# Sample attention of a hybrid decoder step: keys and values awaited apart, the softmax in PSUM, the values in two halves

## The diff under test

The keys' and the values' transfers count on semaphores of their own, and the scores wait only for the keys; the values are awaited ahead of the products that read them. Keys and values are issued ahead of the sinks, and the sinks come in two transfers of 64 rows rather than eight of 16. For that the 64 rows of a sequence are reordered from (key head, group member, token) to (group member, key head, token). The exponentials are written to the PSUM banks of the scores (`SE`), a step earlier; the row sums read PSUM, and the normalised probabilities go from there to `SM`. The transposes move ahead of unit 5, and the products with the values are halved: the first two key heads ahead of unit 6, the other two ahead of unit 7.

```diff
+        SE = ps[:, 2:4, 0:2 * (WIN + NS)]
 ...
+            head_sinks = bc(vecs[0, VEC["sink"][0]:VEC["sink"][1]], 1, DS)
 ...
             sp.wait_ge(d_split, PG)
             sp.wait_ge(u_stored, 32)
-            s0 = VEC["ssink"][0]
+            sp.wait_ge(q_rope, 2)
+            sp.dma_start(KC[:, :, :, 0:WIN], kcT).then_inc(keys_cached, 16)
+            sp.dma_start(VC, vc).then_inc(values_cached, 16)
             for odd in range(2):
-                for g in range(KVH):
-                    r = 64 * odd + 16 * g
-                    own_sink = vecs[:, s0 + g:s0 + g + 1].rearrange("(m r) o -> m r o", m=QG)[:, 0:DS]
-                    sp.dma_start(SS[r:r + 16, 0:1], own_sink, allow_slow_non_contiguous=True).then_inc(sinks_in, 16)
-            sp.wait_ge(q_rope, 2)
-            sp.dma_start(KC[:, :, :, 0:WIN], kcT).then_inc(caches_in, 16)
-            sp.dma_start(VC, vc).then_inc(caches_in, 16)
+                sp.dma_start(SS[64 * odd:64 * odd + 64, 0:1], head_sinks, allow_slow_non_contiguous=True)\
+                    .then_inc(sinks_in, 16)
             stream(w_in, 24, 28, first=24)
 ...
+                if j == 4:
+                    act.wait_ge(s_sm, 2)
+                    act.activation(SE, SM.rearrange("p (a c) n -> p a (c n)", a=2), ACT.Exp).then_inc(s_exp, 1)
+                    act.activation(SX[:, 1, 0:4], SX[:, 1, 0:4], ACT.Exp).then_inc(s_exp, 1)
                 if j == 5:
-                    act.wait_ge(s_sm, 2)
-                    act.activation(SM, SM, ACT.Exp).then_inc(s_exp, 1)
-                    act.activation(SX[:, 1, 0:4], SX[:, 1, 0:4], ACT.Exp).then_inc(s_exp, 1)
-                if j == 6:
                     act.wait_ge(s_pt, 1)
                     act.activation(CS, TB.rearrange("p (a b) -> p a b", a=4), ACT.Copy).then_inc(s_ptc, 1)
 ...
-                    ve.tensor_copy(QD[r, half, :, 16 * g:16 * g + 16].rearrange("p b (m i) -> p m b i", m=QG),
+                    ve.tensor_copy(QD[r, half].rearrange("p b (m n) -> p m b n", m=QG)[:, :, :, DS * g:DS * g + DS],
                                    qp[r, half, :, SEQ:T].rearrange("p m (b i) -> p m b i", b=DB))
 ...
-            cached = ps[:, 2:4, 0:2 * (WIN + NS)].rearrange("p a (c n) -> p a c n", c=2)
+            cached = SE.rearrange("p a (c n) -> p a c n", c=2)
 ...
-            ve.wait_ge(sinks_in, 16 * 2 * KVH)
+            ve.wait_ge(sinks_in, 32)
             softmax(SM, WIN + NS, bc(SS[:, 0], 1, 4), slice(0, 4), s_sm)
-            divide(SM, WIN + NS, slice(0, 4), s_exp, 2, s_prob)
+            ve.wait_ge(s_exp, 2)
+            sx = [SX[:, n, 0:4].rearrange("p (a c) -> p a c", a=2) for n in range(4)]
+            link(ve.tensor_reduce(sx[2], cached, AX_X, ALU.add))
+            link(ve.tensor_tensor(sx[2], sx[2], sx[1], ALU.add))
+            link(ve.reciprocal(sx[3], sx[2]))
+            ve.tensor_tensor(SM.rearrange("p (a c) n -> p a c n", a=2), cached, bc(sx[3], 3, WIN + NS), ALU.mult)\
+                .then_inc(s_prob, 1)
 ...
                 if j == 3:
                     pe.wait_ge(q_side, 1)
-                    pe.wait_ge(caches_in, 32)
+                    pe.wait_ge(keys_cached, 16)
 ...
-                if j == 6:
+                if j == 5:
                     pe.wait_ge(s_prob, 1)
 ...
-                if j == 7:
-                    pe.wait_ge(s_ptc, 2)
-                    pe.wait_ge(v_copied, 2)
+                if j in (6, 7):
+                    if j == 6:
+                        pe.wait_ge(s_ptc, 2)
+                        pe.wait_ge(v_copied, 2)
+                        pe.wait_ge(values_cached, 16)
                     pn = SM[0:NS].rearrange("p a b -> p (a b)")[:, 0:4 * P]
-                    pn, pc = (t.rearrange("p (b g m i) -> p b g m i", b=DB, g=KVH, m=QG)
+                    pn, pc = (t.rearrange("p (b m g i) -> p b g m i", b=DB, g=KVH, m=QG)
                               for t in (pn, CS.rearrange("p a n -> p (a n)")))
-                    for two in range(2):
-                        outs = [OB[64 * odd:64 * odd + 64, P * two:P * two + P].rearrange(
-                            "p (m b i) -> p b m i", m=QG, b=DB) for odd in range(2)]
+                    two = j - 6
+                    outs = [OB[64 * odd:64 * odd + 64, P * two:P * two + P].rearrange(
+                        "p (m b i) -> p b m i", m=QG, b=DB) for odd in range(2)]
+                    for odd in range(2):
+                        g = 2 * two + odd
+                        pe.matmul(outs[odd], VS[0:NS, HD * g:HD * g + HD], pn[:, :, g], start=True, stop=False)
+                    for b in range(DB):
                         for odd in range(2):
                             g = 2 * two + odd
-                            pe.matmul(outs[odd], VS[0:NS, HD * g:HD * g + HD], pn[:, :, g], start=True, stop=False)
-                        for b in range(DB):
-                            for odd in range(2):
-                                g = 2 * two + odd
-                                last = pe.matmul(outs[odd][:, b], VC[:, b, HD * g:HD * g + HD], pc[:, b, g],
-                                                 start=False, stop=(b == DB - 1))
-                    last.then_inc(s_pv, 1)
+                            last = pe.matmul(outs[odd][:, b], VC[:, b, HD * g:HD * g + HD], pc[:, b, g],
+                                             start=False, stop=(b == DB - 1))
+                    if j == 7:
+                        last.then_inc(s_pv, 1)
                 gate_unit(0, j)
```

More of the change, by code:

```diff
@@ L320, in layer @@
         x_hi, x_lo = sem("x_hi_ready"), sem("x_lo_ready")
-        consts_in, caches_in, sinks_in, state_in, keys_in, x_again = (
-            sem(n) for n in ("consts_in", "caches_in", "sinks_in", "state_in", "keys_in", "x_again"))
+        consts_in, keys_cached, values_cached, sinks_in, state_in, keys_in, x_again = (
+            sem(n) for n in ("consts_in", "keys_cached", "values_cached", "sinks_in", "state_in", "keys_in", "x_again"))
         d_split, k_rope, q_rope = sem("pooled_split"), sem("k_rotated"), sem("q_rotated")
```

## The computation

```python
def _sink_attention(q, k, v, q_pos, k_pos, sinks):
    s = jnp.einsum('...qkgd,...skd->...kgqs', q, k).astype(jnp.float32) * (HEAD_DIM ** -0.5)
    dist = q_pos[..., :, None] - k_pos[..., None, :]
    valid = (k_pos[..., None, :] >= 0) & (dist >= 0) & (dist < WINDOW)
    s = jnp.where(valid[..., None, None, :, :], s, NEG_INF)
    sink = sinks.astype(jnp.float32).reshape(N_KV_HEADS, Q_GROUP)[:, :, None, None]
    m = jnp.maximum(jnp.max(s, axis=-1, keepdims=True), sink)
    p = jnp.exp(s - m)
    denom = jnp.sum(p, axis=-1, keepdims=True) + jnp.exp(sink - m)
    p = (p / denom).astype(v.dtype)
    return jnp.einsum('...kgqs,...skd->...qkgd', p, v)

def _attn_sample(q, k, v, cache_k, cache_v, sinks):
    ...
    k_all = jnp.concatenate([cache_k, k], axis=1)
    v_all = jnp.concatenate([cache_v, v], axis=1)
    ...
    o = _sink_attention(qg, k_all, v_all, q_pos, k_pos, sinks)
    return o.reshape(DB, T, ATTN_WIDTH), k_all[:, -L:], v_all[:, -L:]
```

## Baseline

| | before |
|---|---|
| time, median of 3 runs | 2343.46 us (2342.12 to 2343.97) |
| profiled execution, its own time | 2343.74 us |
| span of the profile | 2342.0 us |
| TensorE busy (PE) | 2321.7 us, 99% |
| GpSimd busy (POOL) | 1700.1 us, 73% |
| VectorE busy (DVE) | 1408.9 us, 60% |
| ScalarE busy (ACT) | 883.2 us, 38% |
| TensorE's share of the chain that ended last | 92% |
| mean granted TensorE clock | 0.996 |

### Profiler output for the unedited kernel

How to read it: one execution, slowest core, us unless ns; L and a number is a source line. 1 busy time by engine, 2 the same in 40 slices (tenths; PEclk the granted TensorE clock), 3 DMA queues, 4 the chain that set the end, 5 groups by cost and what they waited for, 6 DMA issues and landing times.

```text
span 2342.0 us, 48210 instructions
## 1 busy us (share of the span) xinstructions
PE 2321.7 (99%) x17575; PEld 2313.3 (99%) x17575; DVE 1408.9 (60%) x2373; ACT 883.2 (38%) x1109; POOL 1700.1 (73%) x702
## 2 busy tenths in 40 slices
PE   9999999999999999999999999999999999999997
PEld 9999999999999999999999999999999999999997
DVE  3965464355669964555656550657666777766655
ACT  5435453345533444333333333333333333333334
POOL 4866667776677777767666667777777777777775
PEclk9999999999999999999999999999999999999998
DMA  7554445654455555666666667866666666666653
GB/s 254 170 183 137 144 140 204 205 182 156 145 164 183 191 184 187 208 213 214 211 208 208 209 208 242 284 217 207 205 209 219 216 217 205 202 206 215 199 164 113
DMA packets 141276, 458.25 MB, mean 196 GB/s; under 512 B 14449, under 2 KB 37233, under 8 KB 140657
## 3 DMA queue, kind: packets, MB, share of 16 engines
q1 hardware_dynamic: 116944, 416.42, 55.1%
q10 hardware_dynamic: 24264, 40.93, 4.7%
HBM read 416.40 MB, written 43.28 MB: 196 GB/s over the span
## 4 chain that ended last, share of the span: by engine, by line
PE 92%; POOL 3%; issue 2%; SPq 1%; DMA 1%; ACT 0%; DVE 0%; POOLq 0%; ACTq 0%; DVEq 0%
PE ps L1405 30%; PE ps L1406 30%; PE ps L1411 29%; POOL w_lo L708 3%; PE ps L1690 1%; SPq L640 1%; PE ps L1616 1%; PE ps L1635 0%; DMA F<-in_vc 0%; PE ps L615 0%; ACT R L965 0%; PE ps L1541 0%; PE ps L1552 0%; SPq L660 0%; DMA R<-in_xT 0%
## 5 line engine op out<-in xcount | busy, mean ns | idle before, releaser
L708 POOL TENSOR_TENSOR w_lo<-raw,w_hi 128x1024 fp32r<-128x1024 f32 x692 | 1691.7, 2467 | 625.7 <-ACT w_hi L735 595.7
L735 ACT ACTIVATE w_hi<-raw 128x1024 fp32r<-128x1024 f32 x690 | 692.2, 1052 | 693.8 <-PE ps L1411 661.8
L1405 PE MATMUL ps<-a_hi,w_hi 128*128 128x288 f32 x3072 | 830.4, 297 | 0.0
L1406 PE MATMUL ps<-a_lo,w_hi 128*128 128x288 f32 x3072 | 828.8, 296 | 0.0
L1405 PE MATMUL ps<-b_hi,w_hi 128*128 128x288 f32 (+1 forms) x2432 | 656.2, 296 | 0.4 <-ACT w_hi L735 0.4
L1406 PE MATMUL ps<-b_lo,w_hi 128*128 128x288 f32 (+1 forms) x2432 | 655.1, 295 | 0.0
L1405 PEld LDWEIGHTS ps<-a_hi,w_hi 128*128 128x128 f32 x3072 | 579.2, 189 | 2.4 <-issue 2.3
L1406 PEld LDWEIGHTS ps<-a_lo,w_hi 128*128 128x128 f32 x3072 | 578.8, 188 | 0.1
L1406 PEld LDWEIGHTS ps<-b_lo,w_hi 128*128 128x128 f32 x2432 | 457.9, 188 | 0.1
L1405 PEld LDWEIGHTS ps<-b_hi,w_hi 128*128 128x128 f32 x2432 | 456.8, 188 | 0.9 <-issue 0.8
L1411 PE MATMUL ps<-a_hi,w_lo 128*128 128x288 f32 x3072 | 437.7, 295 | 0.0
(11 more groups left out here) (234 smaller groups left out, 1253.7 us busy)
## 6 DMA issues: line engine op xcount, KB each, us to landing
raw<-in_peer_u SPq DMA_DIRECT2D x256, 512.0 KB, 4.3
raw<-in_peer_v SPq DMA_DIRECT2D x256, 512.0 KB, 4.1
raw<-in_w_in SPq DMA_DIRECT2D x96, 512.0 KB, 4.0
gelu_scratch<-F ACTq DMA_DIRECT2D x32, 576.0 KB, 5.7
gate_scratch<-g_stage ACTq DMA_DIRECT2D x36, 512.0 KB, 6.0
F<-gelu_scratch SPq DMA_DIRECT2D x32, 576.0 KB, 6.2
raw<-in_w_out SPq DMA_DIRECT2D x32, 512.0 KB, 3.8
raw<-in_w_query SPq DMA_DIRECT2D x32, 512.0 KB, 3.9
```

The lines of the kernel that those rows point to most:

```text
L708: pool.tensor_tensor(wl[:, j, s], raw[:, j, s], wh[:, j, s].bitcast(F32), ALU.subtract).then_inc(lo_ready, 1)
L735: act.activation(wh[:, k, s], raw[:, k, s], ACT.Copy).then_inc(hi_ready, 1)
L1405: pe.matmul(out, w, mh(k), start=(n == 0), stop=False)
L1406: pe.matmul(out, w, ml(k), start=False, stop=False)
```

## Timing with the edit

The kernel needs nearly the same time, 0.29% less.

| | before | after |
|---|---|---|
| time, median of 11 runs | 2343.44 us (2341.70 to 2344.84) | 2336.36 us (2335.93 to 2336.89) |
| span of the profiled execution | 2342.0 us | 2334.6 us |
| TensorE busy | 2321.7 us | 2318.4 us |
| mean granted TensorE clock | 0.996 | 0.998 |

The ratio is 0.9971 (95% interval 0.9964 to 0.9979): 7.1 us faster, or 4.9 to 8.4 us by the interval. The forecast was 2335.5 us.

The account below looks back on a forecast made before the run. TensorE was taken to set the end almost everywhere; gains of 4.4 (wait), 1.7 (scores' clock), 0.4 (transposes' idling) and 1.7 us (clock after the values) sum to 8.2 us, giving 2335.5 us, between 2333.5 and 2339.0.

Parts of the forecast that it names:

- the wait of 4.4 us: Ahead of the sample's scores: keys issued about 6 us earlier land before TensorE's unit ends, so its wait goes, 4.4 us.
- the scores would run at full clock: Sample's scores: with no idling ahead, full clock and about 2.4 us instead of 4.08 us, 1.7 us gained.
- the idling of 0.4 us ahead of the transposes: Transposes of the probabilities: normalisation read from PSUM takes nearer 1 us than 2.83 us, so TensorE's 0.4 us idling goes.
- the last 1.7 us: After the values' products: halved with a full unit between, most of the 3.80 us at clock 0.55 goes, 1.7 us gained.
- nothing would take the gain back: Stages after the sample attention: they keep TensorE nearly full, so nothing should take back the summed 8.2 us.
- forecast gain of 8.2 us: Whole change, in the first eight gate units: the sum 4.4 + 1.7 + 0.4 + 1.7 us.

## Afterwards

### Why the prediction was right in its time, and where a step of it was wrong

**The main cause of the gain is that TensorE no longer stands ahead of the sample's scores, and so runs them at full clock.** Before, the eight transfers of sinks, 5.49 us of issuing, stood ahead of the cached keys and values on SyncE, and the scores waited for both; TensorE stood for 4.46 us, and the scores then ran at a granted clock of 0.58. The wait and the slow scores were 6.14 us of the 7.29 us by which the stage of the sample attention became shorter (48.28 us before, 40.99 us after, from ScalarE's eviction of gate unit 2 to VectorE's first read of the prompt's scores). Two parts of the edit act on this wait, and they overlap. With the order of the transfers alone changed in the kernel before, the wait was 0.72 us and the scores took 2.39 instead of 4.07 us: the stage became 5.38 us shorter. With the sinks put back ahead in eight transfers and all else as after, so with the keys awaited apart, the wait was 1.60 us and the scores again took 2.39 us: 4.54 of the 6.14 us. Either part removes most of it, and it takes both to remove all. The keys awaited apart in the kernel before, with nothing else, were not run.

**That the wait of 4.4 us would go was right.** It was argued that the keys, issued about 6 us earlier, would land near 151.3 us even if they took as long as the values had, 8.38 us. They took 8.7 us and landed at 152.0 us, 1.9 us before TensorE wanted them.

**That the scores would run at full clock was right, 1.7 us.** They took 2.39 us after and 4.07 us before. Where TensorE had stood 4.46 us, the clock behind it was 0.58; where it had stood 1.60 or 0.72 us, it was 1.00. In one more kernel, in which TensorE stood 4.2 us ahead of the prompt's scores, it was 0.59 behind that. The Trainium skill, "TensorE: Matmul & The Clock Gate", under "What's actually happening", puts it so: "the default state is throttled, and activity releases the throttle"; these four gaps agree. DMA traffic does not explain it: its share was 0.97 under the slow scores and 1.00 under the fast ones.

**That the idling of 0.4 us ahead of the transposes would go was right.** VectorE's normalisation of 640 elements took 2.81 us out of SBUF and 0.82 us out of PSUM, each with GpSimd subtracting weights beside it, and the transposes had no idle time ahead of them. The Trainium skill, "SBUF — State Buffer", under "Who interferes with whom", says that a VectorE instruction with two SBUF inputs contends with a GpSimd instruction that reads SBUF, and that one with at most one SBUF input does not, outside the 2-port modes; these two durations agree. The gate unit with the transposes became 0.67 us shorter (7.94 and 7.27 us between ScalarE's evictions), a little more than the idling.

**The step that failed is the reason given for the last 1.7 us.** It was said that the products with the values, 2.80 us of very small ones, bring the clock down when they stand in one piece, and that halving them keeps it up. The clock did stay up after the change. But with the values put back into one piece, all else as after, the clock behind the piece was 1.00 in both profiled executions, and with the transposes also back in their old place it was 1.00 again. The fall appeared in the kernel before (0.55) and in the kernel with the order alone (0.57). Those two have the idling of 0.4 us ahead of the transposes and some ahead of the scores, and the probabilities in the old row order with the exponentials in SBUF; the two kernels with the values whole and no fall have none of these. Which of them is the cause, or whether it was chance, wasn't isolated and stays open. So that this term came in, at 1.5 us (the gate unit with the whole piece took 10.92 us with the fall and 9.41 us without), was luck as far as the halving goes.

**That nothing would take the gain back was wrong, by about 1 us, and it was the halving that took it.** The halves end the last product with the values at 185.86 us, while ScalarE is busy rounding weights until 186.95 us and copies the sample's output only then; behind that stand eight VectorE copies that the prompt's first scores need, and TensorE waited 0.83 us. The gate unit between the values and the prompt's scores took about 6.6 us at full clock, where it took 8.1 us before, but that alone is not the reason: with the values whole it also took about 6.6 us and hid the same copies, since there ScalarE had finished its rounding 0.43 us before the values ended. With the halves and the copies run early, ahead of VectorE's wait for the sample's output, the wait was gone too and the stage 0.90 us shorter (40.09 against 40.99 us). With the values whole the stage was 39.90 us. So halving the values is not shown to gain anything, and cost about 1 us of the stage.

The sum by the traces: 6.14 us of waiting and slow scores, 0.67 us at the transposes and 1.5 us of clock after the values are 8.3 us, and the stage without the halving was 8.4 us shorter than before; the halving takes 1.09 us of it, and the stage shows 7.29 us. The forecast gain of 8.2 us is nearly what the change gives without its halved values. The forecast time, 2335.5 us, lies 8.2 us below the single profiled execution, 2343.74 us; from the median it would be 2335.3 us.

### What to carry to other kernels

SyncE issued its transfers in program order, so a handful of tiny transfers ahead of the large ones delayed these by their issue time, 5.49 us here; put what the next consumer waits for first, let it wait only for what it reads, and ask when each transfer lands. A wait on the engine that sets the end costs twice when its clock falls behind it: here 4.46 us of standing and 1.68 us of slow scores. When work is moved from one unit to another, look at what each other engine does at the new moment, above all at chains that go over two of them. And change one thing at a time: of the edits made here together, the halving of the values and the earlier place of the transposes are not shown to have gained anything.

### What the runs showed of the hardware that was not expected

- A VectorE copy of 32 x 288 elements in SBUF takes 0.30 us, but in the kernel that copied the sample's output first, the three of eight that started just after one of GpSimd's subtractions of weights had begun took 2.40 to 2.48 us and ended within 0.2 us of its end. Moving ScalarE's work by 2 us changed how often this happened, and the wait of TensorE from 0.83 to 4.2 us. The Trainium skill, "SBUF — State Buffer", under "SBUF: two separate sides", describes an exclusive lock, held for a whole instruction, on a pair of ports that both engines use; the ends of these copies agree.
- 2.8 us of the same number of very small matmuls were followed by a clock near 0.55 in two kernels and by 1.00 in three profiled executions of two others, which read the probabilities in another row order and had no idling ahead of scores and transposes; the cause was not isolated.
- A gap of 1.60 us on TensorE left the clock at 1.00 behind it; gaps of 4.2 and 4.46 us were followed by 0.59 and 0.58.
- The cached keys landed 6.4 us after their issue in the kernel before, where the DMA share just ahead of it was 0.01, and 8.7 us after it in the kernel after, where a load of weights ran up to it.
